# A state-space scan's compact input matrices, more places for the first weights, and a shuffle in pieces of 16

**Profile.** One profiled execution on the slowest core, in us unless ns is written; L12 is line 12 of the kernel. 1 busy time (PEld: TensorE's weight loads), 2 busy tenths in 40 slices (PEclk: granted clock), 3 DMA queues, 4 the chain that ended last, 5 costly groups with the idle time before them and its releaser, 6 DMA issues.

```text
span 954.4 us, 9104 instructions; the slowest of 8 cores (826.2 to 954.4 us)
## 1 busy us (share of the span) xinstructions
PE 553.2 (58%) x3032; PEld 253.7 (27%) x3032; DVE 625.8 (66%) x1532; ACT 164.0 (17%) x385; POOL 244.1 (26%) x259
## 2 busy tenths in 40 slices
PE   4699898775365555446554554634665755703335
PEld 1288577763011121002110121100211122300003
DVE  7897765468476668565674546666557548896755
ACT  5766111122000010101010010000102012210001
POOL 4025031102123233233332222223333300023430
PEclk9899989988566587677777757677767985755657
DMA  8975989979999999999999999899999999899995
GB/s 278 307 235 155 330 265 335 323 238 315 344 343 329 340 344 335 321 335 335 341 330 336 343 332 339 290 337 342 360 390 375 368 309 314 309 334 331 342 379 208
DMA packets 60174, 305.85 MB, mean 320 GB/s; under 512 B 9952, under 2 KB 10592, under 8 KB 35296
## 3 DMA queue, kind: packets, MB, share of 16 engines
q0 software_dynamic: 32480, 216.55, 65.6%
q1 hardware_dynamic: 26928, 88.02, 27.6%
q10 hardware_dynamic: 720, 0.71, 0.2%
HBM read 305.12 MB, written 0.13 MB: 320 GB/s over the span
## 4 chain that ended last, share of the span: by engine, by line
DMA 46%; PE 25%; DVE 16%; issue 7%; POOL 3%; ACT 1%; POOLq 0%; SPq 0%; DVEq 0%; ACTq 0%
DMA big<-uv_tab,big 40%; PE upper L1940 10%; DVE big L1443 4%; PE lower L1705 3%; POOL big L729 3%; PE lower L1796 3%; DMA ring<-w_out 2%; DMA cring<-w_cond 1%; DMA big<-w_cond 1%; DVE cond_late L1097 1%; DMA ring<-w_glu 1%; DVE big L1246 1%; PE lower L1760 1%; PE inner L1748 1%; PE inner L1806 1%
## 5 line engine op out<-in xcount | busy, mean ns | idle before, releaser
L1940 PE MATMUL upper<-big 128*32 128x512 f32 x768 | 292.2, 872 | 318.1 <-DVE big L1456 318.0
L729 POOL DMA_INDIRECT big<-uv_tab,big x192 | 198.7, 1035 | 544.2 <-PE upper L1940 370.6
L1443 DVE SCALAR_TENSOR_TENSOR pT_before<-big,inner 128x1024 bf16<-128x1024 f32 x96 | 117.2, 1220 | 120.8 <-DMA big<-uv_tab,big 111.3
L1940 PEld LDWEIGHTS upper<-big 128*32 128x32 f32 x768 | 55.1, 136 | 521.2 <-issue 519.9
L1443 DVE SCALAR_TENSOR_TENSOR big<-big,inner 128x1024 bf16<-128x1024 f32 x96 | 117.2, 1221 | 101.8 <-DMA big<-uv_tab,big 71.0
L935 ACT ACTIVATE act_gelu<-big 128x2 f32<-128x2 f32 (+1 forms) x97 | 19.7, 204 | 559.4 <-DVE big L1443 558.0
L1705 PE MATMUL lower<-big,ring 128*128 128x160 f32 x384 | 62.6, 323 | 14.4 <-DMA ring<-w_out 5.0
L1705 PEld LDWEIGHTS lower<-big,ring 128*128 128x128 f32 x384 | 58.4, 207 | 19.5 <-issue 13.1
L545 POOL DMA_DIRECT2D big<-w_cond x28 | 15.1, 540 | 86.2 <-DVE big L1097 48.5
L1097 DVE SCALAR_TENSOR_TENSOR cond_late<-cond_late,c_row 128x1024 f32<-128x1024 f32 x28 | 33.8, 1220 | 0.0
L1097 DVE SCALAR_TENSOR_TENSOR big<-big,c_row 128x1024 f32<-128x1024 f32 x28 | 33.3, 1221 | 0.0
(11 more groups left out here) (347 smaller groups left out, 764.1 us busy)
## 6 DMA issues: line engine op xcount, KB each, us to landing
cring<-w_cond SPq DMA_DIRECT2D x31, 512.0 KB, 8.6
big<-w_cond POOLq DMA_DIRECT2D x28, 512.0 KB, 10.9
cond_late<-w_cond SPq DMA_DIRECT2D x28, 512.0 KB, 8.5
big<-w_cond SPq DMA_DIRECT2D x22, 512.0 KB, 8.6
scan_cols<-w_cond SPq DMA_DIRECT2D x9, 512.0 KB, 10.6
ring<-w_glu SPq DMA_DIRECT2D x8, 512.0 KB, 7.9
ring<-w_out SPq DMA_DIRECT2D x8, 512.0 KB, 10.8
ring<-peer_wq SPq DMA_DIRECT2D x8, 512.0 KB, 8.5
```

Source lines behind the costliest of these rows:

```text
L729: nc.gpsimd.indirect_dma_start(gathered[:, n % GATHERS], None, UV_TAB[g // SEEN], bass.IndirectOffsetOnAxis(ids[:, g % 3, s:s + 1], 0), bo ...
L1443: v.scalar_tensor_tensor(dump[n % 2], gathered[:, k, 0:D], 1.0, h_tok, ALU.mult, ALU.mult, accum_out=act_sum[:, g % 2, s:s + 1]).then_inc( ...
L1940: done = mm(bank[SUM_BANKS[half]][part, :], spread[:, g % 2, s], gathered[:, k, D + half * 512:D + half * 512 + 512], start=s < QUAD, stop ...
```

**Starting point.**

| | before |
|---|---|
| median of 3 runs | 956.75 us (954.58 to 971.97) |
| the profiled execution's own time | 956.21 us |
| its span, slowest core (core 3) | 954.4 us |
| spans of the 8 cores | 826.2 to 954.4 us |
| PE, DVE, ACT, POOL busy | 58%, 66%, 17%, 26% |
| HBM read, mean rate | 305.12 MB, 320 GB/s |
| chain that ended last | DMA 46%, PE 25%, DVE 16%, issue 7% |
| granted TensorE clock, core 3 | 0.755 of full speed |

**Reference program.**

```python
cond = (silu(c) @ w_cond + b_cond).reshape(B, N_COND, D_MODEL)
h = modulate(rmsnorm(x, norm_mix[0]), m[:, 0], m[:, 1])
u = (h @ w_in).reshape(B, S, S5_GROUPS, S5_GROUP)
lb_re, lb_im, bb_re, bb_im = s5_discretize(a_re, a_im, log_dt, b_re, b_im)
bu_re = einsum('gpc,sgc->sgp', bb_re, u)
bu_im = einsum('gpc,sgc->sgp', bb_im, u)
_, _, xr, xi = lax.associative_scan(combine, (a_re, a_im, bu_re, bu_im), axis=0)
y = einsum('gcp,sgp->sgc', c_re, xr) - einsum('gcp,sgp->sgc', c_im, xi) + d * u
y = gelu(y); y = y * sigmoid(y @ w_glu + b_glu); y = y @ w_out
# then x += gate * y, rmsnorm + modulate, and per token and head:
act = gelu(einsum('td,tkd->tk', xc, u_tab[idc])) * gc
out = einsum('tk,tkd->td', act, v_tab[idc])
```

**Patch.**

`b_steps` loses its zeros (16 columns per pair), so that one addition writes all partitions and one transpose takes two pairs. `into_state` then holds two pairs in 128 partitions, and a pulse becomes four products of 64 rows by 64 states, two per pair, each with its own half of `u_steps`. The shuffle moves pieces of 16 partitions instead of 32, twice as many transfers: the first half's are issued by SyncE (three quarters) and ScalarE (one quarter), the second half's by GpSimd. The first condition blocks get 14 places instead of 6. Row 4 and three early columns are loaded ahead of the shuffle, and 32 columns are loaded early instead of 30. Work of ScalarE and VectorE ahead of the first product is put in another order.

```diff
+FIRST_SLOTS = (*range(14), 0, 4)
+AHEAD = 3
-EARLY_COLS = 30
+EARLY_COLS = 32
...
-        into_state = area(0, PAIRS, 2, P)
+        into_state = area(0, PAIRS // 2, 2, P)
-        b_steps = area(22528, 2, PAIRS, STEP, 32)
-        u_steps = area(12288, KC, QUAD, STEPS_N)
+        b_steps = area(26624, 2, PAIRS, STEP, 16)
+        u_steps = area(12288, KC, 2, 2, STEPS_N)
...
+        first_slots = cond0 + [area(k * D, D) for k in range(4, KC)] + [area(22528 + k * D, D) for k in range(4)]
...
+        def shuffle(eng, half, quads):
+
+            eng.wait_ge(s_evac, 4 * half + 4)
+            chunks = slice(4 * half, 4 * half + 4)
+            for q in quads:
+                for g in range(2):
+                    for i in range(STEP):
+                        to, at = 64 * (q % 2) + 16 * i, 32 * q + 16 * g
+                        eng.dma_start(u_steps[to:to + 16, chunks, q // 2, g], uT[at:at + 16, chunks, i]).then_inc(s_ustep[half], 16)
...
-                if i >= len(cond0):
-                    sp.wait_ge(s_cpe, i - len(cond0) + 1)
-                sp.dma_start(cond0[i % len(cond0)], w_cond0[i]).then_inc(s_c0[i % len(cond0)], 16)
+                k = FIRST_SLOTS[i]
+                if FIRST_SLOTS.index(k) < i:
+                    sp.wait_ge(s_cpe, FIRST_SLOTS.index(k) + 1)
+                sp.dma_start(first_slots[k], w_cond0[i]).then_inc(first_in[k], 16)
...
-            def shuffle_first():
-
-                half = 0
-                sp.wait_ge(s_evac, 4)
-                for q in range(QUAD):
-                    for i in range(STEP):
-                        sp.dma_start(u_steps[32 * i:32 * i + 32, 4 * half:4 * half + 4, q],
-                                     uT[32 * q:32 * q + 32, 4 * half:4 * half + 4, i]).then_inc(s_ustep[half], 16)
...
+            rows(4)
             for n in range(SLOTS + len(SPARE_BLOCKS), AT["w_glu"] + SLOTS - 1):
                 load_block(n)
-            shuffle_first()
+                if n < SLOTS + len(SPARE_BLOCKS) + AHEAD:
+                    load_place(sp, "early", n - SLOTS - len(SPARE_BLOCKS))
+            shuffle(sp, 0, range(3))
             load_block(AT["w_glu"] + SLOTS - 1)
-            rows(*range(4, ROWS_N))
+            rows(*range(5, ROWS_N))
...
-            for q in range(QUAD):
-                for i in range(STEP):
-                    pool.dma_start(u_steps[32 * i:32 * i + 32, 4:8, q], uT[32 * q:32 * q + 32, 4:8, i]).then_inc(s_ustep[1], 16)
-            for n in range(EARLY_COLS):
+            shuffle(pool, 1, range(QUAD))
+            for n in range(AHEAD, EARLY_COLS):
                 load_place(pool, "early", n)
...
-                for g in range(2):
-                    rows = slice(64 * g, 64 * g + 64)
-                    v.tensor_tensor(b_steps[rows, :, :, i, 16 * g:16 * g + 16], part[0][rows], part[1][rows], ALU.add)\
-                        .then_inc(s_bwide, 1)
+                v.tensor_tensor(b_steps[:, :, :, i], part[0], part[1], ALU.add).then_inc(s_bwide, 1)
...
-                for fill in (2 * ch, 2 * ch + 1):
...
-                    for k in range(4):
-                        last = nc.tensor.transpose(bank[into_bank(fill)][:, k * P:k * P + P],
-                                                   b_steps[:, k % 2, 2 * fill + k // 2].rearrange("p a b -> p (a b)"), ident[:])
-                    last.then_inc(s_into, 1)
+                for k in range(4):
+                    pairs = slice(4 * ch + 2 * (k // 2), 4 * ch + 2 * (k // 2) + 2)
+                    last = nc.tensor.transpose(bank[into_bank(ch)][:, k * P:k * P + P],
+                                               b_steps[:, k % 2, pairs].rearrange("p a b c -> p (a b c)"), ident[:])
+                last.then_inc(s_into, 1)
...
                 for c in range(2):
                     for q in range(4):
-                        last = mm(bank[2 + q][:, c * STEPS_N:c * STEPS_N + STEPS_N], into_state[:, 4 * ch + q, c],
-                                  u_steps[:, ch, q], start=True, stop=True)
+                        at = slice(64 * (q % 2), 64 * (q % 2) + 64)
+                        for g in range(2):
+                            states = slice(64 * g, 64 * g + 64)
+                            last = mm(bank[2 + q][states, c * STEPS_N:c * STEPS_N + STEPS_N],
+                                      into_state[at, 2 * ch + q // 2, c, states], u_steps[at, ch, q // 2, g], start=True, stop=True)
...
             w_in_product(0)
-            into_turns(2)
-            into_turns(3)
-            w_in_product(1)
             into_turns(4)
             into_turns(5)
-            w_in_product(2)
+            w_in_product(1)
             into_turns(6)
             into_turns(7)
-            for m in range(3, KC):
+            for m in range(2, KC):
                 w_in_product(m)
```

More of the change, by code:

```diff
@@ L110 @@
 assert ROWS_SO_FAR[-1] == ROWS_N
-GLU_COLS, OUT_COLS, QUERY_COLS = (2, 1, 1, 1, 1, 1, 1, 1), (1, 1, 1, 1, 1, 1, 1, 1), (1, 1, 1, 1, 1, 1, 1, 0)
+GLU_COLS, OUT_COLS, QUERY_COLS = (2, 1, 1, 1, 1, 1, 1, 1), (2, 1, 1, 1, 2, 1, 1, 1), (1, 1, 1, 1, 1, 1, 1, 0)
 BEFORE_GLU, BEFORE_QUERY = 4, 2
 assert sum(GLU_COLS + OUT_COLS + QUERY_COLS) + BEFORE_GLU + BEFORE_QUERY == EARLY_COLS
-C_SETS = (1, 3, 2, 4)
+C_SETS = (1, 2, 3, 4)
 PHASE_COLS = (0, 3, 4, 4, 3)
@@ L461, in build @@
             [scan_cols[:, 2]]
-        FREE_BY = [None] * 3 + [(s_direct, 1)] * 2 + [(s_pulse, k + 1) for k in range(KC)] + [(s_state, 2 * KC)] * 4 + [None]
-        ROW_PLACES = [(0, 1, 2, 17, 5, 3, 4, 6)[k % 8] for k in range(ROWS_N)]
-        EARLY_PLACES = [7, 8, 9, 10, 11, 12, 5, 3, 4, 6, 13, 14, 15, 16, 7, 8, 9, 10, 11, 12, 13, 14, 15, 16, 8, 9, 10, 11, 12, 13]
+        first_slots = cond0 + [area(k * D, D) for k in range(4, KC)] + [area(22528 + k * D, D) for k in range(4)]
+        FREE_BY = [None] * 3 + [(s_direct, 1)] * 2 + [(s_pulse, 2 * k + 2) for k in range(4)] + \
+            [(s_cpe, FIRST_SLOTS.index(len(cond0) + k) + 1) for k in range(4)] + [(s_state, 2 * KC)] * 4 + [None]
+        ROW_PLACES = [(0, 1, 2, 17, 12, 3, 4, 5)[k % 8] for k in range(ROWS_N)]
+        EARLY_PLACES = [9, 10, 11, 6, 7, 8, 12, 3, 4, 5, 13, 14, 15, 16, 9, 10, 11, 8, 12, 13, 14, 15, 16, 9, 10, 11, 8, 12, 13, 14, 15, 16]
         assert len(EARLY_PLACES) == EARLY_COLS
@@ L467, in build @@
                        [("early", _n) for _n in range(EARLY_COLS) if EARLY_PLACES[_n] == _k] for _k in range(len(PLACES))]
-        s_rowin = dict(enumerate(s_cond[:OWN_COLS] + s_c0[:7 - OWN_COLS])) | {17: s_more}
-        row_sets = {_k: len(range(_k - OWN_COLS, 2 * KC, len(cond0))) if OWN_COLS <= _k < 7 else 0 for _k in s_rowin}
+        s_rowin = {0: s_cond[0], 1: s_cond[1], 2: s_cond[2], 3: s_c0[0], 4: s_c0[1], 5: s_c0[2], 12: s_c0[3], 17: s_more}
+        row_sets = {_k: FIRST_SLOTS.count(s_c0.index(s_rowin[_k])) if s_rowin[_k] in s_c0 else 0 for _k in s_rowin}
         s_early = {_k: signal for _k, signal in zip(sorted(set(EARLY_PLACES)), s_got + [sem(f"s_early{i}") for i in range(len(set(EARLY_PLACES)) - GATHERS)])}
-        early_got = [sum(1 for _k in EARLY_PLACES if s_early[_k] is signal) for signal in s_got]
+        first_in = s_c0 + s_chain[0:4] + s_cond[OWN_COLS:]
+        chain_sets = [1 + (1 if _k < AHEAD else 0) if _k < 4 else 0 for _k in range(CHAIN_SLOTS)]
+        early_got = [sum(1 for _k in EARLY_PLACES[AHEAD:] if s_early[_k] is signal) for signal in s_got]
         def place_of(kind, n):
@@ L484, in in_place @@
                 return s_rowin[k], 16 * (row_sets[k] + use + 1)
-            return s_early[k], 16 * (use + 1 - sum(1 for which, _ in PLACE_USERS[k] if which == "row"))
+            if n < AHEAD:
+                return s_chain[n], 16 * 2
+            before = sum(1 for which, m in PLACE_USERS[k] if which == "row" or m < AHEAD)
+            return s_early[k], 16 * (use + 1 - before)
         SOURCE = {"w_in": w_in, "w_glu": w_glu, "w_out": w_out, "peer_q0": peer_wq0,
@@ L531, in late_place @@
             if j >= 0:
-                return chain_slot[j], s_chain[j], 16 * 3
+                return chain_slot[j], s_chain[j], 16 * (chain_sets[j] + 3)
             k = (i - EARLY_COLS) % COND_SLOTS
-            earlier = sum(1 for which, _ in PLACE_USERS[k] if which == "row") if k < OWN_COLS else 0
+            earlier = sum(1 for which, _ in PLACE_USERS[k] if which == "row") if k < OWN_COLS else 1
             return cond_slot[k], s_cond[k], 16 * (earlier + (i - EARLY_COLS) // COND_SLOTS + 1)
@@ L586, in load_block @@
                     k = SPARE_BLOCKS[n]
-                    sp.wait_ge(s_cpe, max(i for i in range(2 * KC) if i % len(cond0) == k) + 1)
+                    sp.wait_ge(s_cpe, FIRST_SLOTS.index(k) + 1)
                 elif n >= SLOTS:
@@ L682, in _ @@
                 load_late(i)
-            load_columns(32)
+            load_columns(30)
             sp.wait_ge(s_final, 1)
@@ L703, in _ @@
             nc.gpsimd.memset(decay[:, :, :, 0:1], 0.0).then_inc(s_ones, 1)
```

(108 more changed lines are left out.)

**Estimate beforehand.** It took an early VectorE and TensorE chain beside a DMA weight stream as the bound: about 7 us off the chain, some 3 given back, and 6.6 us of DMA, overlapping to 7 us; 949 us, 941 to 958 in 8 of 10.

**Effect.** The kernel now needs 1.2% less time.

| | before | after |
|---|---|---|
| median of 10 runs | 954.46 us (952.61 to 971.97) | 943.21 us (937.46 to 945.68) |
| ratio after / before | | 0.988, 95% interval 0.9859 to 0.9901 |
| spans of the 8 cores in the profile | 826.2 to 954.4 us | 809.5 to 948.7 us |
| first product with w_in | 46.3 us | 41.5 us |
| first pulses | 80.9 us | 78.4 us |

A forecast was written before the change was run, and what follows sets the result against it.

The forecast's parts named there:

- the band of 2%: Whole kernel: chance 0.94 of a time within 2% of before, 0.04 faster by over 2%, 0.02 slower by over 2%.
- the sum: Up to the first pulses: about 7 us off the chain, some 3 given back; 6.6 us of DMA; 7 in all.
- The two gains: Ahead of the experts: shorter chain and earlier weights overlap, since one stream follows the other; 7 us in all, no more.
- Bytes ahead: Ahead of the shuffle: 2 MB moved into a slow DMA stretch leaves 6.6 us less to carry behind it, mostly real.
- VectorE's 5.0 us off the chain: Input matrices of four steps: one addition instead of two of 1.24 us each, so 4 x 1.24 = 5.0 us go.
- keep pace: Before the first pulses: 14 places let the first condition blocks keep pace with the shorter chain; no size of its own.
- The shuffle gives part of the lead back: Before the first pulses: doubled transfers hold them to about 77 us, giving back some 3 of the 7 us.
- The rival: Shuffle: longer issue delays later pulses and block loads; 9 us more on GpSimd, less 4 of lead, 962 us; no chance given.

**Why the prediction was wrong.**

The forecast was 949 us from 956.75, a gain of 7.8; the measured medians are 943.21 and 954.46, a gain of 11.3 us. The direction, the band of 2% and the range held; the size was short. **The main cause of the gain is that the scan's eight rounds shrank from 60.8 to 51.9 us.** In a round TensorE's pulses and the arriving rows of condition weights are one chain. Two parts of the change shortened it: 2 MB of weights loaded before the shuffle (the DMAs that rearrange the outputs of the w_in products for the pulses), and pulses in quarter products. With both undone the rounds took 59.8 us, and the whole kernel stood at 0.9963 (0.9925 to 1.0001) of the time before, where the full change has 0.988. The rest of the lead at the first product with w_glu (10.9 us) is the 2.5 us by which the first pulses came sooner.

- **The step that failed: the sum had no term for the pulses.** It had additions, transposes and bytes, but put a round of pulses at nothing and gave no reason, though the diff turns each product into quarters. A round's pulses fell from 2.0 to 0.69 us, eight times, 10 us of TensorE. Full-size pulses alone made the rounds 3.9 us longer and brought the time to 954.5 us on a chip whose kernel before took 959.3 (ratio 0.9993, 0.9948 to 1.0039). Against 0.988 that is about 11 us, of which 6.2 show at the first gather. The Trainium skill, "TensorE: Matmul & The Clock Gate", section "Part 3: Packing small matmuls — row/col tiling", says that products on different tiles of the array run concurrently. The trace is in line with it: 32 records of 64 rows by 64 states take 0.69 us, 22 ns each, where 16 records of full size take 2.00, 125 ns each; how much of this is running side by side and how much the smaller weights, no run here separates.
- **"The two gains overlap ... I count 7 us in all, no more": not too low for what it counted, but a third gain adds to it.** The two gains are the shorter work ahead of the first pulses and the bytes. With full-size pulses the changed kernel has just these, and it reached w_glu 5.7 us and the first gather 3.4 us ahead of the kernel before, or up to 1 us more, since on that chip the first w_in product, which the edit does not touch, started at 42.5 us instead of 41.5. "No more" holds only if TensorE time saved in the rounds is hidden behind the DMA stream, and it is not. Without the 2 MB ahead the rounds took 57.5 us, with full-size pulses 55.8, with neither 59.8: both parts count, and little of them overlaps (1.6 us). A row is loaded into the place of an earlier row once TensorE has used it, so TensorE's delay and the DMA's follow each other in a round.
- **That the time fell inside the range is in part luck.** The lead at the first pulses was 2.5 us where about 4 were forecast, and the bytes gave less than 6.6 us; the pulses, which were not in the sum, more than made up for both.
- **Bytes ahead, 6.6 us forecast, "most of it is real": right.** The hole of 120 GB/s between 60 and 80 us filled to 198, and taking the 2 MB back cost 5.6 us of the rounds and 4.3 us at the first gather (ratio 0.9946, 0.9911 to 0.998). The difference is a price that the forecast left out: with the 2 MB ahead the first pulses start 1.0 us later.
- **VectorE's 5.0 us off the chain: gone, but not for that price.** VectorE finished its matrices 8 us earlier, at 31.0 us; then the 16th condition block ended the wait, its product starting at 37.4. The first w_in product came 4.8 us sooner. With the first condition blocks in six places instead of 14 it came 2.1 us later again, and with the additions doubled and the transposes and pulses tripled 2.6 us later. So the places, which the forecast only let "keep pace", were a term of their own, about as large as the shorter work. Over that product the lead grows to 6.1 us with the clock: it took 5.38 us before, where 46 to 52 us were granted 0.72 of full speed, and 3.69 us after at 1.00. The changed kernel has a product of 5.38 us at 69.6 us instead, where 69 to 75 us were granted 0.72.
- **The shuffle gives part of the lead back: right, and more than forecast.** From the first w_in product to the first pulses 36.9 us passed instead of 34.6, in spite of half the transposes. The forecast had the pulses at 77 us, they came at 78.4, and at 77.4 without the 2 MB ahead. ScalarE's eight issues took 7.2 us between two evacuations and made TensorE wait 4.9 us, but with those eight moved to GpSimd the products ended 6.5 us ahead of the pulses, which still came at 78.7: SyncE's 24 issues take 17 us and hold them then. The Trainium skill, "DMA: Bandwidth & Descriptors", section "Issuing engines are not separate DMA queues", calls the sequencer's time to start a DMA usually small relative to the DMA itself. For one transfer the trace agrees: 0.70 us of issue against a median of 6.8 us from issue to landing. But transfers overlap and the issues of a queue follow each other, so 24 of 16 KB each take 16.8 us, and only 3.1 us pass from the end of the last issue to the pulses.
- **The rival, 962 us through late pulses behind GpSimd's queue, did not come.** GpSimd's 32 issues took 16.3 us (17.8 forecast), to 96.5 us, and the fifth pulses started 0.3 us late for them.

Between w_glu and the gathers 1.3 us of the lead went, and 1.7 us more than the lead at the gathers shows in the medians at the end. Two condition columns (1 MB) are loaded early instead of late, which would fit both; that was not tested.

**What to carry to other kernels.**

Where an engine's use of a buffer releases the next load into it, engine time and transfer time are in series even when DMA is about 90% busy (0.89 from 100 to 130 us here), and both are worth saving; take the length of that loop, and not the busiest resource, as the price. Read the diff for every operation whose shape changes and give each a term of its own: here products cut to quarters were three times as fast in sum. And when small transfers are doubled, count the issues per queue ahead of the first consumer: here they took 17 us, and the transfers behind the last one about 3.

**What the runs showed of the hardware.**

- Tripling TensorE's products in a stretch brought in pauses of 2.0 to 4.4 us amid products that wait for nothing the profile shows, 13.7 us in sum (median of the cores) against 1.6. What they are was not settled.
- An issue of a 16 KB transfer between on-chip areas took 0.70 us on SyncE (16.80 / 24), 0.90 on ScalarE (7.17 / 8) and 0.51 on GpSimd (16.32 / 32).
- TensorE's clock fell after a wait: in the changed kernel the product behind the 4.9 us wait took 5.38 us where its neighbours took 3.5, and 69 to 75 us were granted 0.72 of full speed, which is a mixture of its levels of 2.4 and 1.2 GHz.
